# Low weights of four steps in each feed-forward made by VectorE, and high weights at the entry issued before sums of x

### Which function is being tuned?

```python
m = rmsnorm(h, norm_mlp)
h = h + jnp.square(jax.nn.relu(m @ w_up)) @ w_down      # w_up 1024 x 4096, w_down 4096 x 1024
...
h2 = rms_norm(x, norm_mlp_g_2)
x = x + jnp.square(jax.nn.relu(h2 @ w_up_2)) @ w_down_2
```

### Which lines change?

In each feed-forward, the low weights of step 9 of the up part, and of the first step of product 4 of the first chunk and of products 4 and 5 of the last chunk (`(c, q, m)` = (0, 3, 0), (3, 3, 0), (3, 4, 0)), are made by VectorE in one subtraction of 128 x 512. GpSimd waits for it, does one tiny addition and counts the step in `part_lo`. At the entry ScalarE makes the high weights of steps 0 and 1 before `t_hi(5)`, and those of steps 5 and 6 before `t_hi(4)` and not in the loop. A semaphore (`zeros`) is merged into another.

```diff
+        VECTOR_LOW = (9, *(step_index(c, q, 0) for c, q in ((0, 3), (DCH - 1, 3), (DCH - 1, 4))))
...
                     pool.wait_ge(s["part_hi"], b * STEPS + g + 1)
+                    if g in VECTOR_LOW:
+                        pool.wait_ge(s["vector_low"], b * len(VECTOR_LOW) + VECTOR_LOW.index(g) + 1)
+                        nc.gpsimd.tensor_tensor(idle[:, 0:1], idle[:, 1:2], idle[:, 1:2], ALU.add).then_inc(s["part_lo"], 1)
+                        continue
...
-                t_hi(5)
                 part_hi(0)
                 part_hi(1)
+                t_hi(5)
                 t_hi(6)
-                part_hi(2)
-                part_hi(3)
-                part_hi(4)
+                for g in range(2, 7):
+                    part_hi(g)
                 t_hi(4)
...
-                    for ahead in {0: (), U_STEPS + 2: (), U_STEPS + 3: (3, 4), U_STEPS + 5: (), U_STEPS + 6: (3, 4)}.get(g, (4,)):
+                    for ahead in {0: (), 1: (), 2: (), U_STEPS + 2: (), U_STEPS + 3: (3, 4), U_STEPS + 5: (), U_STEPS + 6: (3, 4)}.get(g, (4,)):
...
+                def weight_low(g):
+                    dve.wait_ge(s["part_hi"], g0 + g + 1)
+                    tt(half_slot(w_lo, u0, g), weight_source(u0, g), half_slot(w_hi, u0, g), ALU.subtract, s["vector_low"])
...
                     up_step(1 + g // 7, g % 7)
+                    if g + 5 in VECTOR_LOW and g < U_STEPS - 5:
+                        weight_low(g + 5)
...
                     down_step(c, q, m)
+                    if U_STEPS + d + 2 in VECTOR_LOW:
+                        weight_low(U_STEPS + d + 2)
```

More of the change, by code:

```diff
@@ L477, in build @@
         for name in (
-            "zeros", "masks_in", "stat_set", "rope_in", "rope_part", "roped", "v_tok_psum", "v_tok",
+            "masks_in", "stat_set", "vector_low", "rope_in", "rope_part", "roped", "v_tok_psum", "v_tok",
             "s_psum", "s_merge", "s_masked", "s_exp", "s_sums", "pt_tri",
@@ L983, in _ @@
             GATES_AND_SUMS = {1: ((2, 3), ()), 3: ((4, 5), (0, 1, 2, 3)), 5: ((6, 7), (4, 5)), 7: ((), (6, 7))}
-            pe.wait_ge(s["zeros"], 1)
+            pe.wait_ge(s["stat_set"], 1)
             for n in range(WARM + WARM_AFTER):
@@ L2075, in take @@
                 tt(dst, pairs[:, parity % 2, :], r_tok[:, :], ALU.mult, evacuated)
-            nc.vector.memset(r_tok[:, 0:P], 0.0).then_inc(s["zeros"], 1)
+            nc.vector.memset(r_tok[:, 0:P], 0.0).then_inc(s["stat_set"], 1)
             dve.wait_ge(params_in, 16)
             nc.vector.memset(stat[:, :], 0.0).then_inc(s["stat_set"], 1)
-            dve.wait_ge(s["stat_set"], 1)
+            dve.wait_ge(s["stat_set"], 2)
             nc.vector.tensor_scalar(LESS_SINK, par[:, P_SINK:P_SINK + QH], -1.0, None, ALU.mult).then_inc(s["stat_set"], 1)
@@ L2216, in _ @@
             dve.wait_ge(s["masks_in"], 16)
-            dve.wait_ge(s["stat_set"], 2)
+            dve.wait_ge(s["stat_set"], 3)
             merge(0)
```

### What does the profiler show before the change?

One profiled execution on the slowest core, in us unless ns is written; L12 is line 12 of the kernel. 1 busy time (PEld: TensorE's weight loads), 2 busy tenths in 40 slices (PEclk: granted clock), 3 DMA queues, 4 the chain that ended last, 5 costly groups with the idle time before them and its releaser, 6 DMA issues.

```text
span 2363.4 us, 40498 instructions
## 1 busy us (share of the span) xinstructions
PE 2339.2 (99%) x15442; PEld 1872.8 (79%) x15442; DVE 1730.1 (73%) x2319; ACT 924.0 (39%) x1478; POOL 1690.3 (72%) x2442
## 2 busy tenths in 40 slices
PE   9999999999999999999999999999999999999998
PEld 7767777777888888888788888888878888888886
DVE  4585656549777787789656777778388777888877
ACT  3152323225333343444424444444163333344443
POOL 5623444457988888988677766557669988898886
PEclk9999999999999999999999999999999999999999
DMA  5200000312444475443022111113114444654342
GB/s 173 72 19 29 29 28 28 117 36 89 166 153 150 147 252 194 170 152 116 19 80 92 46 37 37 37 44 119 47 48 174 156 148 147 241 194 150 125 144 106
DMA packets 110871, 254.55 MB, mean 108 GB/s; under 512 B 9440, under 2 KB 9952, under 8 KB 108512
## 3 DMA queue, kind: packets, MB, share of 16 engines
q1 hardware_dynamic: 105264, 233.43, 28.5%
q10 hardware_dynamic: 5424, 18.62, 2.3%
HBM read 181.75 MB, written 67.63 MB: 106 GB/s over the span
## 4 chain that ended last, share of the span: by engine, by line
PE 85%; DVE 7%; POOL 5%; DMA 1%; issue 1%; ACT 1%; SPq 0%; ACTq 0%; DVEq 0%; POOLq 0%
PE pairs L727 55%; PE mid L727 29%; POOL w_lo L707 4%; DVE work_r L2065 1%; DVE x_lo L2069 1%; DVE work L2486 1%; DVE work L2065 1%; DVE res L2065 1%; PE mid L847 1%; DMA x_lo_raw<-w_down 0%; DVE x_lo L2065 0%; DVE tmp L2065 0%; DVE res L2464 0%; DMA res<-x_t 0%; DMA work<-w_down 0%
## 5 line engine op out<-in xcount | busy, mean ns | idle before, releaser
L727 PE MATMUL pairs<-x_hi,w_hi 128*128 128x512 f32 x1576 | 533.7, 403 | 2.0 <-DVE x_lo L2069 0.9
L727 PE MATMUL pairs<-x_lo,w_hi 128*128 128x512 f32 x1576 | 519.5, 394 | 0.0
L727 PE MATMUL pairs<-x_hi,w_lo 128*128 128x512 f32 x1576 | 472.4, 393 | 0.4
L707 POOL TENSOR_TENSOR w_lo<-w_raw,w_hi 128x128 fp32r<-128x128 f32 x600 | 385.0, 675 | 55.3 <-ACT w_hi L1515 55.2
L673 POOL TENSOR_TENSOR idle<-idle 128x1 f32<-128x1 f32 x77 | 22.6, 293 | 483.9 <-PE pairs L727 474.3
L707 POOL TENSOR_TENSOR w_lo<-work,w_hi 128x128 fp32r<-128x128 f32 x512 | 314.9, 649 | 66.8 <-ACT w_hi L1515 64.9
L727 PEld LDWEIGHTS pairs<-x_hi,w_lo 128*128 128x128 f32 x1576 | 292.0, 188 | 65.3 <-POOL w_lo L707 3.8
L727 PEld LDWEIGHTS pairs<-x_hi,w_hi 128*128 128x128 f32 x1576 | 281.8, 188 | 76.9 <-issue 19.1
L727 PEld LDWEIGHTS pairs<-x_lo,w_hi 128*128 128x128 f32 x1576 | 291.8, 188 | 62.2 <-issue 2.1
L680 POOL TENSOR_TENSOR w_lo<-w_raw,w_hi 128x256 fp32r<-128x256 f32 x308 | 311.1, 1040 | 6.4
L676 POOL TENSOR_SCALAR w_hi<-w_raw 128x256 fp32r<-128x256 f32 x308 | 300.3, 999 | 0.0
(11 more groups left out here) (236 smaller groups left out, 3861.7 us busy)
## 6 DMA issues: line engine op xcount, KB each, us to landing
h_ops<-work SPq DMA_DIRECT2D x224, 256.0 KB, 3.8
w_raw<-w_stream SPq DMA_DIRECT2D x80, 512.0 KB, 3.5
w_raw<-w_up SPq DMA_DIRECT2D x120, 256.0 KB, 3.1
out_sq<-h_ops SPq DMA_DIRECT2D x28, 1024.0 KB, 5.1
x_lo_raw<-h_ops SPq DMA_DIRECT2D x28, 1024.0 KB, 5.5
work<-w_down SPq DMA_DIRECT2D x16, 1024.0 KB, 5.0
out_sq<-w_down SPq DMA_DIRECT2D x8, 1024.0 KB, 5.6
x_lo_raw<-w_down SPq DMA_DIRECT2D x8, 1024.0 KB, 5.3
```

The costliest lines, as they stand in the source:

```text
L707: ins = nc.gpsimd.tensor_tensor(low[:, part], raw[:, part], high[:, part], ALU.subtract)
L727: return nc.tensor.matmul(out, w, x, start=start, stop=stop)
```

### How long did it take before?

| what | value |
|---|---|
| time, median of 3 runs | 2367.86 us (2361.47 to 2368.12) |
| profiled execution: time, span | 2365.18 us, 2363.4 us |
| TensorE matmuls busy | 2339.2 us, 99% of the span |
| GpSimd busy | 1690.3 us, 72% |
| VectorE busy | 1730.1 us, 73% |
| ScalarE busy | 924.0 us, 39% |
| low weights on GpSimd (L707), shares of the chain that ended last | 4% |
| weight loads of TensorE that waited for L707, whole span | 7.6 us (13 waits) and 4.9 us (10 waits) |

### What did the forecast say?

TensorE, busy 99% of the span, bounds the kernel, so only gaps in its queue pay: 2 x (2.9 + 1.8) = 9 us, less about 1 us, takes 2365 to 2357 us; range 2351 to 2364 us, 8 times in 10.

### Faster or slower?

Run time stayed within half a per cent, up by 0.43%.

The kernel with the change took 2376.07 us (median of 5 runs, 2374.25 to 2377.15), the kernel before 2365.16 us (5 runs, 2361.47 to 2368.12): ratio 1.0043, 95% interval 1.0032 to 1.0053. It is slower by 10.9 us between the medians. The forecast was 2357 us.

A forecast was written before the change was run, and what follows sets the result against it.

The forecast's parts named there:

- the price of a subtraction on VectorE: Moving one step's low weights costs VectorE 0.82 us, hands GpSimd back 2 to 3 us; about 1 us deducted in all.
- The step in the first chunk: First chunk of the feed-forward: its moved step stands where no wait was seen, so it was given nothing.
- The last chunk's gain: Last chunk: weight loads waited 2.5 us for GpSimd's low weights; mostly to go, 1.8 us per feed-forward.
- The entry's gain: Entry of each feed-forward: the 2.9 us that weight loads waited for GpSimd's low weights should go entirely.
- GpSimd was short of time at these places: Entry and last chunk: GpSimd makes low weights at a pace close to TensorE's; 10.8 us of waits over two feed-forwards.
- a waiting load does delay the matmuls behind it almost fully: TensorE's queue: a waiting weight load delays the matmuls behind it almost fully, so the waits were priced as path.
- The way to a slower kernel that was named: VectorE waits in order for ScalarE's high weights, 1 to 2 us at each of eight places: 2376 us; slower given 0.06.

### Why was the prediction wrong?

**The main cause.** VectorE's list reaches the low weights of two of the three down steps, (0, 3, 0) and (3, 3, 0), too late, in both feed-forwards. The high weights of step (3, 3, 0) were ready at 1100.2 us, VectorE began the subtraction at 1106.43 us, and TensorE's weight loads stood 2.99 us waiting for it; four such stalls and the losses right behind them cost 14.5 us, of which 3.1 us came back later. With only the three down steps on VectorE the kernel took 2378.85 us against 2366.67 us. With the whole change, but the same subtractions two steps earlier in VectorE's list, it took 2367.45 us against the same 2366.67 us. So neither the work on VectorE nor the tiny addition on GpSimd makes the loss: the place in the list does.

**The step that failed first: the price of a subtraction on VectorE.** The forecast set 0.82 us on VectorE against 2 to 3 us taken off GpSimd, and took off about 1 us in all for a VectorE that is nearly full in the last chunk. The 0.82 us was about right (0.69 us measured). What it left out is when VectorE gets there: the price is the queue ahead of the instruction, not the instruction. From 1099.16 us to 1106.43 us VectorE worked without a gap through additions of results, sums of weights and low parts of x that stood ahead of the new instruction, in a kernel whose page has it busy for 73%. In place of 1 us for both last chunks the late steps there cost 8.6 us. GpSimd, which counts steps in order, had to wait as well and lost 5.96 and 4.62 us that it would have worked in.

**The step in the first chunk was given nothing.** It stood where no wait had been seen, and that was read as "no gain and no loss". It cost 2.26 us of stall and 1.50 us right behind it in the first feed-forward, 1.46 and 0.68 us in the second. With no wait to close, the handover had nothing to win there and could be late all the same.

**The last chunk's gain.** Forecast at 1.8 us per feed-forward. Waits for GpSimd did go, and 1.2 and 1.1 us came back behind the stalls; but the stall and the slow step behind it cost 4.3 us each time (2.95 + 1.34 and 2.97 + 1.33). Even in time, it was hardly a gain: with the subtractions two steps earlier, 2.9 us of waits for GpSimd in the first feed-forward's down part turned into 2.7 us of new waits for low parts of x that VectorE makes.

**The entry's gain.** Forecast at 2.9 us per feed-forward, it was mis-sized, 1.8 and 1.9 us by step 11, and then it was given back: at step 17 TensorE was 0.8 us ahead in the first and 1.1 us behind in the second. The loads of the weights of the third pair (up steps 14 to 20) go out behind a sum on VectorE that was only 0.2 us earlier, and VectorE waited 3.8 and 4.4 us for them in place of 2.5 us. With step 9 and the entry alone those waits were 3.9 and 4.3 us, and the kernel took 2367.63 us, no faster than 2366.67 us before. With that sum also moved ahead of three others it took 2362.94 us against 2366.42 us; so the place of that sum decides whether a gain lasts, but how much of the 3.5 us is the entry's and how much the earlier loads' own is not shown. Why VectorE could go on only 4.4 us after the loads' issue, against 3.3 us before, is open.

**The clock, not thought of.** The stalls of 3.0 us were each followed by a stretch at a lower granted clock (0.65 over 4.4 us), and so was the first chunk's stall of 2.30 us in the first feed-forward (0.63 over 4.6 us): in part at the 1.2 GHz level. The Trainium skill (TensorE: Matmul & The Clock Gate, What's actually happening) names two levels of the clock, 1.2 and 2.4 GHz, set by how busy the engine has been. The trace agrees, with eight weight loads in 3.15 us behind the stall and in 1.77 us at full clock. Right behind these stalls 1.34 and 1.50 us more were lost, about half of the stall itself or above. The length of the stall does not settle it alone: one of 1.5 us (first chunk, second feed-forward) left the clock at 1.00, and so did two of 2.35 and 2.37 us at the same step with only the three down steps on VectorE. What decided there is open.

**What was right.** GpSimd was short of time at these places (the waits for its pieces fell from 12.5 to 9.2 us), and a waiting load does delay the matmuls behind it almost fully (2.99 us of stall, 2.95 us later). The way to a slower kernel that was named came out at 2376 us, the measured time, by luck, for the mechanism was another: it had VectorE waiting for ScalarE's high weights, and those had been ready for 6.2 us in the last chunk and 4.9 us in the first.

### What carries over to other kernels?

Before work is handed to a second engine, read on that engine's timeline when it would reach it, against when the consumer wants it; a duration and a mean busy share say nothing of that. If the engine that gives the work away still counts the steps in order, a late handover stops it too, so put the new instruction into the other list where its input comes ready. After a gap is closed, look for the next transfer whose issue hangs on an engine whose list did not get faster: here the gain ended there.

### What did the runs show of the hardware?

The same tiny addition of 128 x 1 on GpSimd took 0.19 us at step 9, where VectorE had one of its inputs in PSUM (`pairs`), and 1.11 us in the first chunk, where VectorE was in the middle of four 128 x 512 sums with both inputs in SBUF; there it lay between the low weights and TensorE's start and added to the stall. The Trainium skill (GPSIMD Engine Reference, Specifications) says that GpSimd shares its SBUF interfaces with VectorE and contends with instructions that have two SBUF inputs. The trace agrees with 0.19 and 1.11 us, but not with that as the whole account: in the last chunk the addition took 0.51 us, also beside a sum with both inputs in SBUF, and no run here took VectorE's sums away.
